# Convolution, differential attention and mixture of experts: input scaled by token tile, a and g in column halves, 16 taps on TensorE

## The chip, the cores and the metric

The kernel runs on one core of a Trainium2 chip. The metric is the device time of one execution in microseconds (us); lower is better. Engines are named as in the profile: PE is TensorE, DVE is VectorE, ACT is ScalarE, POOL is GpSimd, SP is SyncE, which here only issues DMAs.

## What is computed

One layer over 512 tokens of width 1024, in fp32:

```
u = rms_norm(x, norm_mix_g)
a, g, q, k, v = split(u @ w_in, 512 columns each)
c = silu(layer_norm(conv31(a * sigmoid(g)) + conv_b))      # causal, 31 taps, one filter per channel
q, k = rms_norm over 64, with gains                        # 4 heads, 2 maps of 64 each
s_m = q_m k_m / 8 + bias[head, bucket(kpos - qpos)]        # chunked causal mask
p = softmax(s_0) - lam * softmax(s_1);  o = rms_norm(p @ v) * gain * 0.2
h = x + concat(c, o) @ w_out
out = h + moe(rms_norm(h))                                 # 32 experts, top 4 of them per token
```

lam is made of exponentials of two dot products. The softmaxes are per query row.

## The kernel before

Everything is written out by hand, per engine, with semaphores; each engine runs its own list in order. Weights are read in fp32 and multiplied in two parts: ACT copies a chunk of 128 x 2048 to fp32r (`whi`, `hi_front`, L550), DVE subtracts it from the original (`wlo`, `lo_front`, L822), and PE makes three matmuls per product (`split_mm`, L1170 to L1172). The activations u have the same two parts, `uT_hi` (ACT, L557) and `uT_lo` (DVE, L828).

The work comes in these stages.

- **Start.** Four 512 KB tiles of x are loaded. PE makes rows of the relative bias from a one-hot table (L1177, L1178), ACT evicts them (L544), SP stores them to DRAM and reads them back skewed. ACT squares and sums the four tiles, takes one root over all, DVE scales all four (L819), PE turns them (L1184), ACT and DVE evict u in eight blocks, scaled with the gain vector `gmix`, which a small DMA brings (L533).
- **Chunks.** w_in comes in ten 1 MB chunks c of 512 rows x 512 columns, two for each of a, g, q, k, v, through a ring of six slots; SP loads chunk c when chunk c - 6 is used. PE loops `for c in range(10)`, 48 matmuls each. Four chunks of w_out follow. ACT evicts a (L567), applies the sigmoid to g (L574), DVE multiplies (L850). Then DVE does the convolution as 124 passes over 128 x 512, four channel groups by 31 taps (`conv`, L863 and L867), of which 92 are ordered between the splits of chunks 6 to 10 and the scaling of q and k (L875). PE turns q inside chunk 9 and k behind it (L1194); ACT evicts qT, DVE kT (L893).
- **Attention.** 16 units i = (block of 128 queries, head), 4 heads for each of 4 blocks; keys are 128, 256, 384, 512 wide. PE: scores of unit i + 2 (L1242 to L1245, three products for each of two maps), turn of the probabilities (L1318), values of unit i - 1 (L1302). DVE: row maximum (L903), reciprocals, the join of the two maps in two passes (L920, L921), then six taps (`TAPS_BESIDE`) in units 0 to 4. ACT: exponentials, copies; the root and square of o per block (L622, L625). The layer norm of the convolution is threaded in by unit number: means in unit 5 (L1257), centring in 6, variance in 7 (L1264), norm in 8, SiLU in 9, split in 10. From unit 11 on (`FIRST_TILE`) PE adds one tile per unit of the conv half of the output projection to h (eight tiles, j = 0 to 7, DVE adds each, L947); what is left comes behind unit 15. Then o is scaled and turned (L1329) and the attention half of the projection follows.
- **Router and experts.** Logits, top 4, places in a slot table by scatter, then a loop of 32 items with 12 chunks of 1 MB each.

The order round the change is thus the written one. In DVE's list, for instance:

```
lo_front(6); conv(20); lo_front(7); conv(20); lo_front(8); conv(18); qk_scale(0, q_tok)
lo_front(9); conv(18); lo_front(10); conv(16); qk_scale(1, k_tok); lo_front(11)
for h in range(H):
    dve.wait_ge(qkT_done, H + h + 1)
    TS(kT[:, h, :], bank(4 + h), kg, None, ALU.mult).then_inc(kT_evac, 1)
dve.wait_ge(lam_exp, 1)
```

Of the kernel before, what the change touches and what calls it, by code (L numbers as in the profile page):

```python
# [30 lines left out]
P = 128  # L31
S, D = 512, 1024
T, KT = S // P, D // P
DC = 512
# [20 lines left out]
UP, DOWN = 8, 4  # L55

# [20 lines left out]
def build(nc, x, norm_mix_g, w_in, conv_w, conv_b, conv_ln_g, conv_ln_b, q_norm_g, k_norm_g,  # L77
# [3 lines left out]
    with ctx:  # L81
# [12 lines left out]
        c0 = (RING + HI) * CW * 4  # L94
        ident = at("ident", [P, P], F32, c0)
# [69 lines left out]
        att = at("att", [P, 2, 8], F32, c0 + 3584)  # L165

# [39 lines left out]
        def bank(i, n=1):  # L206
# [15 lines left out]
        ss1_done, xs_done, xT_done, uhi_done, u_ready = (  # L222
            sem("ss1_done"), sem("xs_done"), sem("xT_done"), sem("uhi_done"), sem("u_ready"))
# [5 lines left out]
        a_evac, g_sig, conv_in, conv_dve = sem("a_evac"), sem("g_sig"), sem("conv_in"), sem("conv_dve")  # L229
        cw_turned, cw_ready = sem("cw_turned"), sem("cw_ready")  # L230
        qk_evac, v_evac, qk_std, qk_scaled = sem("qk_evac"), sem("v_evac"), sem("qk_std"), sem("qk_scaled")
# [37 lines left out]
        dve_taps = [(c, w) for pair in ((2, 0), (3, 1)) for w in range(TAPS) for c in pair]  # L269
# [7 lines left out]
        FRONT_USES = [sum(c % FRONT_RING == s for c in range(N_FRONT)) for s in range(RING)]  # L277
# [23 lines left out]
        def _(sp):  # L301
            for t in range(T):
                sp.dma_start(h1[:, t, :], x[t * P:(t + 1) * P, :]).then_inc(x_loaded[t], 16)
            for c in range(N_FRONT):
                if c == FRONT_RING:

                    sp.wait_ge(brow_evac, 2 * H)
# [4 lines left out]
                if c >= FRONT_RING:  # L312
                    sp.wait_ge(chunk_used, c - FRONT_RING + 1)
                if c < 10:
                    g, kh = c // 2, c % 2
                    src = w_in[kh * 512:(kh + 1) * 512, g * DC:(g + 1) * DC]
                else:
                    n, kh = W_OUT[c - 10]
                    src = w_out[kh * 512:(kh + 1) * 512, n * 512:(n + 1) * 512]
                sp.dma_start(ring[:, c % FRONT_RING, :].rearrange("p (k n) -> p k n", k=4),  # L320
                             src.rearrange("(k p) n -> p k n", p=P)).then_inc(slot_loaded[c % FRONT_RING], 16)
# [11 lines left out]
            for m in range(2 * UP + DOWN):  # L333
# [4 lines left out]
                if m >= PER_ITEM:  # L338
                    sp.wait_ge(chunk_used, chunk(0, m) - PER_ITEM + 1)
                elif m >= FRONT_RING:  # L340
                    last = max(c for c in range(N_FRONT) if c % FRONT_RING == slot(m))
                    sp.wait_ge(chunk_used, last + 1)
# [29 lines left out]
        def _(pool):  # L372
# [16 lines left out]
            const(nc.gpsimd.memset(eps, EPS))  # L389
# [139 lines left out]
        def _(act):  # L529
# [5 lines left out]
            act.wait_ge(consts, consts_total[0])  # L535

# [3 lines left out]
            act.wait_ge(act_step, T)  # L540
            nc.scalar.activation(rstd1[:, :], ss1[:, :], ACT.Sqrt, bias=eps, scale=1.0 / D).then_inc(ss1_done, 1)
            for h in range(H):
                act.wait_ge(brow_done, h + 1)
                nc.scalar.activation(rows_st[:, h, 0:512], bank(h), ACT.Copy).then_inc(brow_evac, 1)  # L544
                nc.scalar.activation(rows_st[:, h, 512:REL], bank(4 + h)[:, 0:REL - 512], ACT.Copy).then_inc(brow_evac, 1)
            def hi_front(c):
                act.wait_ge(slot_loaded[c % FRONT_RING], 16 * (c // FRONT_RING + 1))
                if c >= HI:
                    act.wait_ge(chunk_used, c - HI + 1)
                nc.scalar.activation(whi[:, c % HI, :], ring[:, c % FRONT_RING, :], ACT.Copy).then_inc(hi_ready, 1)  # L550
# [10 lines left out]
            act.wait_ge(bias_masked, 1)  # L561
            nc.scalar.activation(bias_hi[:, :, :], bias_raw[:, :, :], ACT.Copy).then_inc(bhi_done, 1)
            hi_front(3)

            act.wait_ge(chunk_used, 2)
            for c in range(4):
# [963 lines left out]
```

## Time and profile before

| | us |
|---|---|
| median of 3 runs | 1508.72 (1507.97 to 1511.87) |
| the profiled execution, device time | 1509.68 |
| its span, first to last instruction | 1508.1 |
| PE busy | 1427.4 (95%) |
| DVE busy | 1281.3 (85%) |
| ACT busy | 1000.1 (66%) |
| POOL busy | 257.0 (17%) |

The page's second part cuts the span into 40 slices of 37.7 us, a digit is the busy share in tenths, GB/s what the DMA engines moved:

```profile
PE   7996799939999999999999999999999999999996
DVE  3499865555899999999999999999999999999994
PEclk9998679958999999999999999999999999999998
GB/s 314 99 88 25 1 1 76 233 102 298 275 378 374 382 375 370 365 359 373 381 364 376 374 355 373 372 360 367 385 354 388 361 353 375 378 370 368 369 279 20
```

How to read the rows further down: a row of the timeline is start, length, engine, source line, operation, output<-input, shapes, count, and in brackets how long the engine stood idle before and what released it. Times are from the span's start. In a row of grouped instructions the busy time, mean ns of one and idle time before follow the bar; neighbours overlap, so busy time divided by count is nearer to what one costs than the mean. An fp32 matmul stands as two records. PEclk and the clock column of the windows are the clock granted to PE as a share of 2.4 GHz. A window row is the stretch, its length, then busy time and instructions of PE, weight loads, DVE, ACT and POOL, then clock, DMA share and GB/s.

### The profile page before, as it was taken

Reading aid. Unit: us, or ns where it says so; the run is one execution under the profiler, and the core shown is the slowest. Engines: PE = TensorE matmul, PEld = TensorE weight load, DVE = VectorE, ACT = ScalarE, POOL = GpSimd, SP = SyncE. Lnnn points to the kernel's source line nnn. Section 1 sums busy time; section 2 is a strip of 40 time slices with the busy share of each in tenths; the row PEclk is TensorE's granted clock in tenths of the full one; section 3 lists DMA queues with packets and bytes.
Section 4 is the critical chain, followed back from the end, with each engine's and each line's share of the span. In section 5 each row is a group of like instructions: output and inputs, shape, how many; then the busy total and the mean of one; then the engine's idle time right before and its main releaser. Section 6 shows DMA issues by size and latency. Waiting matters only on the chain.

```text
span 1508.1 us, 19819 instructions
## 1 busy us (share of the span) xinstructions
PE 1427.4 (95%) x6444; PEld 1161.3 (77%) x6444; DVE 1281.3 (85%) x1030; ACT 1000.1 (66%) x943; POOL 257.0 (17%) x279
## 2 busy tenths in 40 slices
PE   7996799939999999999999999999999999999996
PEld 5885447836788888888888888888888888888884
DVE  3499865555899999999999999999999999999994
ACT  5344264424677777777777777777777777777773
POOL 2000000150011122111221111121122111221111
PEclk9998679958999999999999999999999999999998
DMA  9220002657799999999999999999999999999971
GB/s 314 99 88 25 1 1 76 233 102 298 275 378 374 382 375 370 365 359 373 381 364 376 374 355 373 372 360 367 385 354 388 361 353 375 378 370 368 369 279 20
DMA packets 94695, 445.18 MB, mean 295 GB/s; under 512 B 14863, under 2 KB 14879, under 8 KB 61840
## 3 DMA queue, kind: packets, MB, share of 16 engines
q1 hardware_dynamic: 80704, 421.82, 73.7%
q0 software_dynamic: 11392, 17.61, 4.9%
q10 hardware_dynamic: 2576, 5.46, 1.4%
q8 instruction: 13, 0.21, 0.1%
q14 instruction: 10, 0.08, 0.0%
HBM read 439.43 MB, written 22.43 MB: 306 GB/s over the span
## 4 chain that ended last, share of the span: by engine, by line
PE 87%; DVE 9%; DMA 1%; ACT 1%; issue 1%; POOL 0%; ACTq 0%; POOLq 0%
PE psum L1170 25%; PE psum L1172 25%; PE psum L1171 25%; DVE acc L867 5%; PE psum L1418 2%; PE psum L1443 2%; PE psum L1427 2%; PE psum L1242 1%; DVE wlo L822 1%; DMA slot_table<-payload,dest 1%; PE psum L1452 1%; PE psum L1302 1%; PE psum L1360 1%; PE psum L1177 0%; PE psum L1244 0%
## 5 line engine op out<-in xcount | busy, mean ns | idle before, releaser
L1076 DVE TENSOR_TENSOR wlo<-ring,whi 128x2048 fp32r<-128x2048 f32 x384 | 871.8, 2290 | 88.6 <-ACT whi L724 84.8
L724 ACT ACTIVATE whi<-ring 128x2048 fp32r<-128x2048 f32 x384 | 736.9, 1919 | 244.0 <-PE psum L1172 244.0
L1170 PE MATMUL psum<-whi,xT_hi 128*128 128x512 f32 x1024 | 403.2, 394 | 2.8 <-DVE xT_lo L1082 2.8
L1171 PE MATMUL psum<-whi,xT_lo 128*128 128x512 f32 x1024 | 400.2, 391 | 0.0
L1172 PE MATMUL psum<-wlo,xT_hi 128*128 128x512 f32 x1024 | 400.1, 391 | 0.0
L1170 PEld LDWEIGHTS psum<-whi,xT_hi 128*128 128x128 f32 x1024 | 193.4, 189 | 42.8 <-DVE xT_lo L1082 3.6
L1172 PEld LDWEIGHTS psum<-wlo,xT_hi 128*128 128x128 f32 x1024 | 193.2, 189 | 40.4
L1171 PEld LDWEIGHTS psum<-whi,xT_lo 128*128 128x128 f32 x1024 | 193.5, 189 | 39.1
L1170 PE MATMUL psum<-whi,aT_hi 128*128 128x512 f32 x512 | 203.1, 397 | 1.9 <-ACT y_sb L747 1.9
L1172 PE MATMUL psum<-wlo,aT_hi 128*128 128x512 f32 x512 | 200.4, 392 | 0.0
L1171 PE MATMUL psum<-whi,aT_lo 128*128 128x512 f32 x512 | 199.7, 390 | 0.0
L473 POOL DMA_INDIRECT out<-y_sb,slots x32 | 82.3, 2571 | 418.3 <-ACT y_sb L747 404.4
L1170 PEld LDWEIGHTS psum<-whi,aT_hi 128*128 128x128 f32 x512 | 96.6, 189 | 21.1 <-issue 2.2
L1172 PEld LDWEIGHTS psum<-wlo,aT_hi 128*128 128x128 f32 x512 | 96.4, 188 | 20.8
L1171 PEld LDWEIGHTS psum<-whi,aT_lo 128*128 128x128 f32 x512 | 96.7, 189 | 19.4
L867 DVE SCALAR_TENSOR_TENSOR acc<-u_pad,cw_sb,acc 128x512 f32<-128x512 f32 x120 | 80.5, 747 | 0.0
L485 POOL COPY slots_moved<-slots 128x4 int32<-128x4 int32 x30 | 31.8, 1060 | 259.9 <-DMA out<-y_sb,slots 259.9
L464 POOL DMA_INDIRECT xg<-hn_rows,slots x33 | 34.1, 1034 | 237.5 <-PE psum L1418 189.1
L1170 PE MATMUL psum<-whi,uT_hi 128*128 128x512 f32 x160 | 63.1, 394 | 0.8 <-DVE h L947 0.8
L1172 PE MATMUL psum<-wlo,uT_hi 128*128 128x512 f32 x160 | 62.4, 390 | 0.0
L1171 PE MATMUL psum<-whi,uT_lo 128*128 128x512 f32 x160 | 62.3, 390 | 0.0
L740 ACT ACTIVATE aT_hi<-psum 128x512 fp32r<-128x512 f32 x64 | 34.8, 597 | 39.7 <-PE psum L1427 39.7
(236 smaller groups left out, 1378.4 us busy)
## 6 DMA issues: line engine op xcount, KB each, us to landing
ring<-in_w_gate_up SPq DMA_DIRECT2D x256, 1024.0 KB, 7.5
ring<-in_w_down SPq DMA_DIRECT2D x128, 1024.0 KB, 6.7
ring<-in_w_in SPq DMA_DIRECT2D x10, 1024.0 KB, 13.9
ring<-in_w_out SPq DMA_DIRECT2D x4, 1024.0 KB, 5.1
h<-in_x SPq DMA_DIRECT2D x4, 512.0 KB, 5.4
hn_rows<-hn ACTq DMA_DIRECT2D x4, 512.0 KB
out<-h ACTq DMA_DIRECT2D x4, 512.0 KB, 2.6
bias_rows<-rows_st SPq DMA_DIRECT2D x1, 1280.0 KB, 14.9
```

What stands on the lines that cost most here:

```text
L464: pool.indirect_dma_start(out=xg[:, :], out_offset=None, in_=hn_rows, in_offset=bass.IndirectOffsetOnAxis(ap=slots[:, place, 0:1], axis=0) ...
L473: pool.indirect_dma_start(out=out, out_offset=bass.IndirectOffsetOnAxis(ap=slots[:, place, 0:1], axis=0), in_=y_sb[:, :], in_offset=None, ...
L485: COPY(slots_moved[:, :, token], slots[:, 1:5, token]).then_inc(move_step, 1)
L724: nc.scalar.activation(whi[:, hi_of(number), :], ring[:, slot(number), :], ACT.Copy).then_inc(hi_ready, 1)
L740: nc.scalar.activation(aT_hi[:, half * 4:half * 4 + 4, :], bank(6 + half), ACT.Copy, scale=1.0 / ALPHA).then_inc(aT_hi_done, 1)
L867: STT(out=acc[:, c, :], in0=u_pad[:, c, w:w + S], scalar=cw_sb[:, c, w:w + 1], in1=acc[:, c, :], op0=ALU.mult, op1=ALU.add).then_inc(conv_ ...
L1076: TT(wlo[:, slot(number), :], ring[:, slot(number), :], whi[:, hi_of(number), :].bitcast(F32), ALU.subtract).then_inc(lo_ready, 1)
L1170: MM(o, s_hi, m_hi, start=first, stop=False)
L1171: MM(o, s_lo, m_hi, start=False, stop=False)
L1172: return MM(o, s_hi, m_lo, start=False, stop=last)
L1418: ins = nc.tensor.transpose(bank(6 + half)[:, k * P:(k + 1) * P], xg[:, (half * 4 + k) * P:(half * 4 + k + 1) * P], ident[:, :])
L1427: ins = nc.tensor.transpose(bank(6 + half)[:, k * P:(k + 1) * P], act_sb[:, (half * 4 + k) * P:(half * 4 + k + 1) * P], ident[:, :])
```

## The change

- **Start.** The root's table is loaded by a dummy activation; each tile of x gets its own square, root, reciprocal, scaling and turn. PE's bias rows move behind chunk 0 of w_in, into other banks. Chunk 0 waits for u block by block.
- **Chunks 0 to 3** hold all 1024 rows of 256 columns: a left half, g left half, a right half, g right half. The product a * sigmoid(g) is made per 128 channels straight from PSUM, and the taps of channel groups 0 and 1 start after chunk 1.
- **Taps.** 16 of the 31 taps of group 3 become matmuls of a diagonal (ACT builds 16 of 128 x 128 from the identity, into ring slot 5) with the shifted input, four beside each of units 1 to 4; DVE adds their sum. DVE has 108 passes left: 78 ahead of attention, five beside each of units 0 to 5.
- **k** is evicted by ACT behind v, and lambda's exponential is ACT's last step before attention. Chunks 10 and 11 are split beside units (ACT 0 and 1, DVE 7 and 10).
- **Attention.** The scale 1/8 is put on q's gain, the maximum is negated by the reduction, the maps are joined by one pass (p0 + f * p1, f = -lam' * sum0 / sum1) and 1/sum0 is applied when o is evicted, per unit. The transposed probabilities use one bank, o two. Means come all in unit 6, SiLU in 8, split in 9, first tile in 10.

```diff
+        ROW_BANK, U_BANK = (3, 4, 6, 7), (0, 1, 4, 5)
+        FIRST_PE_TAP = TAPS - PE_TAPS
-        MEAN, CENTRE, SQUARE, VARIANCE, DEVIATION, NORM, SILU, SPLIT, FIRST_TILE = 5, 6, 6, 7, 7, 8, 9, 10, 11
-        TAPS_BESIDE = 6
+        MEAN, CENTRE, SQUARE, VARIANCE, DEVIATION, NORM, SILU, SPLIT, FIRST_TILE = 6, 6, 6, 7, 7, 8, 8, 9, 10
+        TAPS_BESIDE = 5
+        PE_TAPS_BESIDE = (0, 4, 4, 4, 4)
+        FRONT_SLOT = [0, 1, 2, 3, 4, 5, 0, 1, 2, 3, 4, 0, 1, 2]
...
-                    sp.wait_ge(brow_evac, 2 * H)
+                    sp.wait_ge(brow_evac, H + 1)
+                if c < 4:
+                    first = (c % 2) * DC + (c // 2) * 256
+                    src, parts = w_in[:, first:first + 256], KT
...
+            nc.scalar.activation(spare, spare, ACT.Sqrt).then_inc(table_set, 1)
             for t in range(T):
                 act.wait_ge(x_loaded[t], 16)
                 nc.scalar.activation(xs[:, t, :], h1[:, t, :], ACT.Square, accum_out=ss1[:, t:t + 1]).then_inc(act_step, 1)
+                nc.scalar.activation(rstd1[:, t:t + 1], ss1[:, t:t + 1], ACT.Sqrt, bias=eps, scale=1.0 / D).then_inc(rstd1_root, 1)
...
+            def diagonals():
+                act.wait_ge(cw_ready, 1)
+                act.wait_ge(chunk_used, 6)
+                for n in range(PE_TAPS):
+                    w = FIRST_PE_TAP + n
+                    nc.scalar.activation(diag[:, n, :], ident[:, :], ACT.Copy,
+                                         scale=cw_sb[:, 3, w:w + 1]).then_inc(diag_ready, 1)
...
             hi_front(9)
-            hi_front(10)
             qk_out(1, k_tok, 4, 8)
-            hi_front(11)
+            diagonals()
...
+            for h in range(H):
+                act.wait_ge(qkT_done, H + h + 1)
+                nc.scalar.activation(kT[:, h, :], bank(4 + h), ACT.Copy, scale=kg).then_inc(kT_evac, 1)
+            act.wait_ge(lam_sum, 1)
             nc.scalar.activation(lam2[:, :], lam2[:, :], ACT.Exp).then_inc(lam_exp, 1)
...
+            def o_out(i):
+                qb, h = units[i]
+                cols = slice(h * DV, (h + 1) * DV)
+                act.wait_ge(pv_done, i + 1)
+                act.wait_ge(inv_ready, i + 1)
+                nc.scalar.activation(o_tok[:, qb, cols], bank(5 + i % 2)[:, 0:DV], ACT.Copy,
+                                     scale=inv_sum[:, i:i + 1]).then_inc(o_evac, 1)
+                nc.scalar.activation(junk[:, cols], bank(5 + i % 2)[:, 0:DV], ACT.Square, scale=inv_sum[:, i:i + 1],
+                                     accum_out=so[:, i:i + 1]).then_inc(o_evac, 1)
...
+            gated(0)
+            gated(1)
+            conv(4)
+            lo_front(4)
+            conv(18)
+            dve.wait_ge(bias_loaded, 16)
+            nc.vector.memset(bias_raw[0:CHUNK, :, S - CHUNK:S], MASKED).then_inc(bias_masked, 1)
+            gated(2)
+            gated(3)
+            lo_front(5)
+            conv(6)
             lo_front(6)
-            conv(20)
+            conv(10)
+            split_bias()
             lo_front(7)
             conv(20)
             lo_front(8)
-            conv(18)
+            conv(6)
             qk_scale(0, q_tok)
             lo_front(9)
-            conv(18)
-            lo_front(10)
-            conv(16)
+            conv(12)
             qk_scale(1, k_tok)
-            lo_front(11)
...
+            conv(2)
             dve.wait_ge(lam_exp, 1)
...
-                link(TS(pd[:, i % 2, 0:nk], prob[:, i % 2, 1, 0:nk], att[:, i % 2, 7:8], None, ALU.mult))
-                STT(out=pd[:, i % 2, 0:nk], in0=prob[:, i % 2, 0, 0:nk], scalar=att[:, i % 2, 6:7],
-                    in1=pd[:, i % 2, 0:nk], op0=ALU.mult, op1=ALU.add).then_inc(pd_ready, 1)
+                STT(out=pd[:, i % 2, 0:nk], in0=prob[:, i % 2, 1, 0:nk], scalar=att[:, i % 2, 7:8],
+                    in1=prob[:, i % 2, 0, 0:nk], op0=ALU.mult, op1=ALU.add).then_inc(pd_ready, 1)
+                nc.vector.reciprocal(inv_sum[:, i:i + 1], att[:, i % 2, 4:5]).then_inc(inv_ready, 1)
...
+            def conv_taps(count):
+                nonlocal tap
+                for n in range(tap, tap + count):
+                    w = FIRST_PE_TAP + n
+                    if n == 0:
+                        pe.wait_ge(conv_in, 4)
+                    pe.wait_ge(diag_ready, n + 1)
+                    ins = MM(bank(7), diag[:, n, :], u_pad[:, 3, w:w + S], start=(n == 0), stop=(n == PE_TAPS - 1))
...
                 if i + 2 < len(units):
                     scores(i + 2)
+                if i < len(PE_TAPS_BESIDE):
+                    conv_taps(PE_TAPS_BESIDE[i])
```

## Rows read from the trace of the kernel before

**Rows 1.** Windows: us, PE, PEld, DVE, ACT, POOL busy (instructions), granted clock, DMA share, GB/s.

```profile
116.00:150.00 34.00, 20.24 (x99) 16.93 (x98) 33.93 (x42) 14.21 (x62) 0.00 (x0) 0.83 0.00 0
```

**Rows 2.** The chain that ended last: start, length, engine, tile, line.

```profile
153.22 0.48 PE psum L1242 x2
187.97 3.78 PE psum L1257 x4
223.98 1.05 PE psum L1242 x2
```

**Rows 3.** Timeline at the start: start, length, engine, line, operation [idle before].

```profile
1.90 0.45 ACTq L533 DMA_DIRECT2D vecs<-in_norm_mix_g  x1
6.60 2.04 PE L1177 MATMUL psum<-oneh,tab_b 32*128 32x512 f32 x2 [6.60 <-DVE tab_b L815]
16.16 1.91 ACT L550 ACTIVATE whi<-ring 128x2048 fp32r<-128x2048 f32 x1
16.33 5.02 PE L1184 MATMUL psum<-ident,xs 128*128 128x128 f32 x32 [0.85 <-ACT rows_st L545]
20.31 5.36 DVE L828 SCALAR_TENSOR_TENSOR uT_lo<-psum,vecs,uT_hi 128x512 fp32r<-128x512 f32 x8
23.18 0.47 PE L1170 MATMUL psum<-uT_hi,whi 128*128 128x512 f32 x1 [1.84 <-DVE uT_lo L828]
```

**Rows 4.** A window at the start; a DMA issue: KB, us to landing.

```profile
4.00:6.00 2.00, 0.00 (x0) 0.00 (x0) 0.17 (x2) 1.17 (x1) 1.29 (x8) 1.00 1.03 387
vecs<-in_norm_mix_g ACTq DMA_DIRECT2D x1, 4.0 KB, 14.2
```

**Rows 5.** Timeline of DVE and ACT in the chunk stage.

```profile
69.70 2.29 DVE L850 TENSOR_TENSOR u_pad<-u_pad,sig_g 128x2048 f32<-128x2048 f32 x1 [8.68 <-ACT sig_g L574]
122.20 0.32 ACT L592 ACTIVATE qk_rstd<-qk_ss,vecs 128x32 f32<-128x32 f32 x1
134.66 2.06 ACT L606 ACTIVATE v_tok<-psum 128x512 f32<-128x512 f32 x4 [1.63 <-PE psum L1172]
```

**Rows 6.** Timeline of PE: q turned, k turned.

```profile
129.97 1.91 PE L1194 MATMUL psum<-ident,q_tok 128*128 128x128 f32 x16
148.39 3.68 PE L1194 MATMUL psum<-ident,k_tok 128*128 128x128 f32 x16 [13.76 <-DVE k_tok L875]
```

**Rows 7.** Groups of DVE by line (the taps); timeline of two units.

```profile
L867 DVE SCALAR_TENSOR_TENSOR acc<-u_pad,cw_sb,acc 128x512 f32<-128x512 f32 x120 | 80.5, 747 | 0.0
162.51 0.42 DVE L903 TENSOR_REDUCE att<-psum 128x2 f32<-128x256 f32 x1
168.00 0.42 DVE L903 TENSOR_REDUCE att<-psum 128x2 f32<-128x256 f32 x1
```

**Rows 8.** Timeline of PE: scores for two maps, then the variance.

```profile
176.35 0.70 PE L1242 MATMUL psum<-kT,qT 64*128 64x256 f32 x2
177.41 0.70 PE L1242 MATMUL psum<-kT,qT 64*128 64x256 f32 x2
199.14 3.59 PE L1264 MATMUL psum<-ln_tmp,inv_dc 128*128 128x512 f32 x8
```

**Rows 9.** Windows in attention.

```profile
153.20:155.50 2.30, 2.28 (x12) 1.77 (x12) 0.81 (x4) 0.00 (x0) 0.00 (x0) 1.00 0.00 0
155.50:174.00 18.50, 16.07 (x45) 10.33 (x44) 16.65 (x38) 5.74 (x20) 0.00 (x0) 0.50 0.00 1
210.00:223.00 13.00, 10.63 (x26) 5.74 (x26) 7.46 (x14) 9.72 (x16) 0.00 (x0) 0.51 0.01 2
```

**Rows 10.** Timeline of PE and ACT at attention's end.

```profile
253.09 2.01 PE L1302 MATMUL psum<-v_tok,pdT 128*128 128x128 f32 x16
257.50 1.28 ACT L666 ACT_TABLE_LOAD   x1
258.80 0.31 ACT L666 ACTIVATE stat<-stat,vecs 128x16 f32<-128x16 f32 x1
261.53 1.91 PE L1329 MATMUL psum<-ident,o_tok 128*128 128x128 f32 x16
```

More of the change, by code:

```diff
@@ L276, in build @@
         units = [(qb, h) for qb in range(T) for h in range(H)]
-        FRONT_USES = [sum(c % FRONT_RING == s for c in range(N_FRONT)) for s in range(RING)]
+        FRONT_SLOT = [0, 1, 2, 3, 4, 5, 0, 1, 2, 3, 4, 0, 1, 2]
+        FRONT_USES = [FRONT_SLOT.count(s) for s in range(RING)]
         def slot(number):
@@ L340, in _ @@
                 elif m >= FRONT_RING:
-                    last = max(c for c in range(N_FRONT) if c % FRONT_RING == slot(m))
+                    last = max(c for c in range(N_FRONT) if FRONT_SLOT[c] == slot(m))
                     sp.wait_ge(chunk_used, last + 1)
@@ L913, in difference @@
                 dve.wait_ge(exp_done, 2 * i + 2)
-                link(nc.vector.reciprocal(att[:, i % 2, 6:8], att[:, i % 2, 4:6]))
-                link(TT(att[:, i % 2, 6:8], att[:, i % 2, 6:8], rlam[:, :], ALU.mult))
+                link(nc.vector.reciprocal(att[:, i % 2, 6:7], att[:, i % 2, 5:6]))
+                link(TS(att[:, i % 2, 7:8], att[:, i % 2, 4:5], att[:, i % 2, 6:7], rlam[:, 1:2], ALU.mult, ALU.mult))
                 if i == 0:
@@ L1216, in _ @@
                         wk = slice(kk * 512, (kk + 1) * 512)
-                        ends = dict(first=(k == 0), last=(k == KT - 1))
-                        if g < 2:
-                            wc = slice(kk * 512 + o * P, kk * 512 + (o + 1) * P)
-                            ins = split_mm(bank(first_bank + o), W_hi[:, wc], W_lo[:, wc], uT_hi[:, k, :], uT_lo[:, k, :], **ends)
-                        else:
-                            ins = split_mm(bank(first_bank + o), uT_hi[:, k, cols], uT_lo[:, k, cols], W_hi[:, wk], W_lo[:, wk], **ends)
+                        ins = split_mm(bank(first_bank + o), uT_hi[:, k, cols], uT_lo[:, k, cols], W_hi[:, wk], W_lo[:, wk],
+                                       first=(k == 0), last=(k == KT - 1))
                     if c == 9 and o == 2:
@@ L1286, in tile_of_conv, with means @@
                 half_rows(bank(7), c, j % T, tile_done if j % T < T - 1 else chunk_used)
-            def last_means():
-                mean_part(3)
-                mean_part(1)
-            beside = {MEAN - 2: lambda: mean_part(2), MEAN - 1: lambda: mean_part(0), MEAN: last_means,
-                      VARIANCE: variance}
+            def means():
+                for c in (3, 2, 0, 1):
+                    mean_part(c)
+            beside = {MEAN: means, VARIANCE: variance}
             scores(0)
```

238 lines of the change are left out of this document (131 added, 107 removed).

## The prediction

> **What bounds the kernel now.** The page's 40 slices come first: from about 340 us on, PE is busy at 9 tenths in every slice. That is the expert loop, which the change does not touch, so all the time in play lies in the first 340 us. There the chain shows one large share that isn't PE: line L867, the taps of the convolution on DVE. The view of windows shows the place. Between 116 and 150 us DVE is busy 33.93 of 34.00 us and PE 20.24 [rows 1]. PE has finished the ten chunks at 134.7, where v's eviction starts, and then stands idle for 13.76 us until DVE has scaled k [rows 5, 6]. DVE scales k late because 92 taps are ordered ahead of it and because it could start them only at 69.70 plus a pass, when both a and g were complete; it had stood idle for 8.68 us before that [rows 5]. Then DVE splits chunk 11 and copies kT, and attention begins on PE at 153.22 [rows 2]. Attention's first units come 5.49 us apart (162.51 to 168.00), of which six taps of 0.67 us take 4.0 [rows 7]. PE works there at the granted clock 0.50, its level of 1.2 GHz [rows 9], and isn't the bound. The means wait for the last tap and start at 187.97; they end at 191.75, and unit 11, with the first projection tile, starts at 223.9 [rows 2, 10].
>
> **The start.** Now PE makes the bias rows first (2.13 us per head, from the first row at 6.60), DVE scales x after all four squares, and the turning of x starts at 16.33; chunk 0 starts at 23.18, when half of uT_lo is there [rows 3]. In the change no bias row stands in the way, x is scaled tile by tile, the square root's table is loaded beforehand, and chunk 0 starts after one block of uT_lo, not after four. Turning 32 blocks costs 5.02 us [rows 3]; the last tile's eight end at about 14. What is late next is the norm's gain vector: issued at 1.90, 14.2 us to landing, so 16.1 [rows 3, 4]. The change leaves its DMA in place. With that, ACT evicts block 0 by 16.8, DVE splits it by 17.5 (5.36/8 = 0.67 us each), and PE then takes three matmuls per block, 0.68 us, just as fast as DVE delivers. The vector may land some us sooner, since the chunks' packets that compete with it are smaller; I take 17.2 for the start, 6.0 earlier. Bounds: 16.0 to 20.5. The far one is this: chunks 0 to 3 are now read in runs of 1 KB instead of 2 KB, which no row here prices. Between an unchanged rate and half of it, chunk 0 would land 0 to 2.7 us later (1 MB at the 387 GB/s of the window from 4 to 6 us, which moved runs of 4 KB and 2 KB) [rows 4]; I take the near end, as 1 KB lies nearest to those.
>
> The Trainium skill, page DMA: Bandwidth & Descriptors, section Specifications, puts the smallest transfer at line rate at 512 B. By that rule the 1 KB runs cost nothing and the far end falls to about 18; the sum keeps both ends.
>
> **The chunk stage on PE.** From 23.18 to 134.66 PE did ten chunks, four small turns (0.36) and q's turns (1.7 of the 1.91) [rows 3, 5, 6], so a chunk is 10.9 us. The new layout has the same 48 matmuls per chunk. The bias rows now stand between chunk 0 and 1: the 2.13 us per head were at half clock (640 columns, four passes, 1.2 GHz), so at 2.4 GHz four heads cost 4.3, and 8.5 at worst. PE ends the chunks at 17.2 + 109.3 + 0.4 + 4.3 + 1.7 = 132.9, 1.8 earlier. Nothing in between stops it: a and g of the first half are there after chunk 1, at 43.8, the sigmoid after 1.3, and the products at 45.9 free banks 0 and 1, which chunk 4 wants at 65.7. The bias store, moved on SP's queue behind the rows' eviction at about 34, goes out over an empty queue, and DVE wants its result only at 63. The loads of later chunks behind it have tens of us to spare.
>
> **DVE and ACT in the chunk stage.** DVE's taps start at 46 instead of 74. In the new order it does 78 taps (52), four products (2.8, a quarter of L850's 2.29 each plus a start), six splits and the bias split at 2.2 (15.4), two scalings of q and k (5.2) and waits some 3 us for the second half of g: 46 + 79 = about 124. The scaling of k is done at 122, before PE is through with chunk 9. ACT ends k's squares 11.0 us after chunk 7 (122.20 against 111.2) [rows 5], which gives 120 and also fits. So the 13.76 us of idling before k's turn go. What is late next is PE itself, then ACT: k's turns 1.7 (16 at full clock, as q's), v's eviction 2.06 from 132.9 on, the four copies of kT after it on ACT, some 2.4, as v's four and a scale more [rows 5, 6]. The scores start at 137.4 instead of 153.2: 15.8 earlier. The 16 diagonals are ACT copies of 128x128; v's four of 128x512 cost 0.52 each [rows 5], so they take at most 8 us, I take 4. They lie behind k's squares at 120, and ACT's next step, qT, comes at 128: chunk 9 hides them. Uncovered they would cost what they take. DVE, in turn, stands idle from 124 to about 139, waiting for lambda's exponential, which ACT now issues last. That idle time is why the 16 taps taken off DVE bring nothing here.
>
> **Attention up to the means.** DVE's unit shrinks from 5.49 to about 4.5: five taps instead of six, and a small scale, a scaling pass and one link fewer. PE now has, in units 1 to 4, four taps more each. A 512-column fp32 product costs 3.59/4 = 0.87 at full clock and 3.78/2 = 1.89 at half [rows 2, 8], so 3.4 or 7.6 per unit. The scores of a 256-wide unit cost 2 x 1.06 at full clock [rows 8], turns and values some 0.6. PE's unit is 5.5 to 6.1, above DVE's 4.5: PE becomes the bound of these units. Units 0 to 5 and the four mean products, now together in unit 6, end 37.1 us after the first scores at full clock; before it was 191.75 - 153.22 = 38.5. The clock stood at 1.00 for 2.3 us after k's turn and then fell to 0.50 for 18.5 us, in which PE had waited 13.76 us and then had little to do [rows 6, 9]. In the changed kernel PE comes from 115 us of dense work, waits some 3 us and is thin until unit 1. I expect a short fall that costs 3.6 (two or three score sets at 2.7 instead of 1.6 and two taps). With it: 40.7, so 2.2 later.
>
> **From the means to unit 11.** Before: 223.9 - 191.75 = 32.2. The square no longer waits behind a late turn (2 us), SiLU is issued one unit sooner and so is the first tile: unit 11 starts with tile 0 already done. Step by step I get 30.9 at full clock, with PE waiting about 2 and 4.5 us for SiLU and the exponentials behind it. That wait was there before too, and the clock was at 0.51 from 210 to 223 [rows 9]. A set of 512-wide scores and part of a tile at half clock add 3.9; I take most of it, 34.0: 1.8 later. One pass of DVE for the join of the two maps instead of two, and the reciprocal behind it, are worth tenths on a chain that PE holds.
>
> **The end of attention.** Units 11 to 15 keep their length, as each has one tile as before. After the last values (254.9) two tiles stood ahead of turning o, at 261.5, and ACT's root at 258.80 after the late split of chunk 13 [rows 10]. Now one tile is left (2.8), and ACT has one head's copy and square (0.8), the table (1.28 at 257.50) and the root (0.31), and DVE about 1.2: 3.7 instead of 6.6, 3.0 earlier. Everything behind (output projection, router, experts) keeps its order and its loads.
>
> **Sum.** -15.8 + 2.2 + 1.8 - 3.0 = -14.8 on a span of 1508.1, that is 1493.3. The profiled execution took 1509.68, so 1494.9; it lies 0.96 above the median 1508.72, so the median is forecast at 1494.
>
> **Rivals.** (a) The clock holds. For it: in the changed kernel PE has less idle time everywhere before unit 9. Then -15.8 - 1.4 - 1.3 - 3.0 = -21.5, 1487. (b) The start is late: 1 KB runs at half the rate, and PE at half clock for the first blocks and for the bias rows, as it was at 6.60 and 16.33. Chunk 0 at 20.5 and bias rows at 8.5 give back 3.3 + 4.2 = 7.5: 1501.5. Against it: the ten chunks ran at 10.9 each from the first on, after 1.84 us of waiting [rows 3]. (c) Slower: PE at half clock through all of attention's first part. Units 1 to 4 then cost 7.6 for taps, 3.75 for scores and 1 for the rest, 12.3 instead of 5.5, which is 27 later against 15.8 + 3.0 won: with the means' 2 x 1.89 more, 1508.7 + 12 = 1521. It turns to the slower side when these units pass 5.5 + 18.8/4 = 10.2 us each. For it: the clock was at 0.50 just here [rows 9]. Against it: PE was then idle or thin, and here the taps themselves fill it. (d) The taps or the new order don't relieve k's turn, because something ahead of it stops DVE (the bias mask, the late half of g): each us of stop is lost only beyond the 11 us between 122 and 133. It would need a stop of over 25 us to take all back: no change, 1508.
>
> **Chances.** Forecast, 1490 to 1498.5: 0.58. (a) 0.22. (b) 0.12. (c) 0.03. (d) and other ways of no change 0.05. A difference under 0.3%, 4.5 us, can't be told from none. Faster by more: 0.92; within: 0.05; slower: 0.03. The range takes in (a) whole and (b) to its middle: 1486 to 1502.
>
> **What would show it.** Chunk 0's first matmul near 17; bias rows at 1.07 us per head after it; v's eviction near 133; k's turn without idle time; DVE idle for some 15 us before the first maximum; first scores near 137; units 1 to 4 about 6 us apart with PE without gaps; the clock near 1.00 there, with a dip before unit 1 and one around unit 9; means ending near 178; the turn of o near 246; an expert loop of equal length. The forecast falls if the units of attention come more than 7 us apart, or if k's turn still waits for DVE.

## The result, and the profile after

The changed kernel took 1506.3 us in the median of 20 runs (1499.39 to 1508.1), against 1509.95 for the kernel before beside it (20 runs, 1507.16 to 1512.09). The ratio is 0.9973, 95% interval 0.9965 to 0.998: 4 us faster, where 15 were forecast. The direction was right, the time lies outside the range of 1486 to 1502.

The profiled execution took 1505.04 (span 1503.4), 4.6 below that of the kernel before. The forecast for it was 1494.9, so 10.1 us have to be found. (The rest of the miss in the median is that this execution lay 1.3 below its median, and that of the kernel before 0.96 above or, by the 20 runs, 0.3 below.)

The page shows the expert loop as before. What there was to win or lose stands in the first eight of the 40 slices:

```profile
PE   6999989939999999999999999999999999999995
DVE  4594865545899999999999999999999999999994
PEclk9999979958999999999999999999999999999998
```

The kernel's windows, placed where it changes behaviour (columns as in [rows 1]):

```profile
116.00:150.00 34.00, 31.29 (x147) 25.63 (x145) 14.89 (x23) 23.34 (x105) 0.00 (x0) 0.91 0.17 62
19.60:24.00 4.40, 4.37 (x10) 3.46 (x11) 4.40 (x7) 4.40 (x5) 0.00 (x0) 0.50 1.10 352
37.80:42.00 4.20, 4.20 (x13) 3.30 (x13) 1.21 (x1) 4.11 (x4) 0.00 (x0) 0.59 0.52 197
143.80:154.50 10.70, 10.66 (x33) 7.94 (x34) 5.90 (x16) 5.46 (x14) 0.00 (x0) 0.51 0.01 2
154.50:160.00 5.50, 5.50 (x14) 2.55 (x13) 5.39 (x14) 0.58 (x5) 0.00 (x0) 0.72 0.00 0
160.00:186.80 26.80, 26.80 (x91) 13.92 (x91) 20.46 (x41) 12.72 (x42) 0.00 (x0) 1.00 0.00 0
200.00:218.00 18.00, 12.85 (x26) 6.14 (x27) 12.33 (x15) 12.54 (x27) 0.00 (x0) 0.55 0.00 0
```

The first line answers [rows 1]: between 116 and 150 us DVE is busy 14.89 us instead of 33.93 and PE 31.29 instead of 20.24. The mechanism of the change does what it says. The lines below it are what the forecast missed. PE counts as busy in nearly all of each of them but the last (12.85 of 18.00 us), and the granted clock is half, or half for most of the time, in five of the six.

The start, timeline of ACT and PE (answers [rows 3]), and the gain vector's DMA (answers [rows 4]):

```profile
14.59 1.91 ACT L562 ACTIVATE whi<-ring 128x2048 fp32r<-128x2048 f32 x1 [3.90 <-DMA ring<-in_w_in]
16.41 2.98 ACT L569 ACTIVATE uT_hi<-psum,vecs 128x512 fp32r<-128x512 f32 x5
19.64 0.76 PE L1214 MATMUL psum<-uT_hi,whi 128*128 128x512 f32 x1 [6.80 <-DVE uT_lo L857]
33.27 1.10 PE L1227 MATMUL psum<-oneh,tab_b 32*128 32x512 f32 x2
vecs<-in_norm_mix_g ACTq DMA_DIRECT2D x1, 4.0 KB, 11.7
```

ACT waits 3.90 us for chunk 0 of the weights. ACT does chunk 0's rounding (1.91 us) ahead of evicting x's turned blocks, so uT is late because of the chunk, and not because of the gain vector, which had landed at 1.90 + 11.7 = 13.6. Chunk 0 then takes 13.4 us, from 19.64 to the turn of the taps at 33.00; before it took 11.1.

From k's turn to the end (answers [rows 2, 5, 6, 8, 10]):

```profile
145.33 0.16 DVE L931 TENSOR_TENSOR vecs<-vecs 128x1 f32<-128x1 f32 x1 [15.88 <-ACT vecs L633]
139.21 1.91 PE L1238 MATMUL psum<-ident,k_tok 128*128 128x128 f32 x16
139.41 2.06 ACT L628 ACTIVATE v_tok<-psum 128x512 f32<-128x512 f32 x4 [1.57 <-PE psum L1216]
143.84 0.72 PE L1312 MATMUL psum<-kT,qT 64*128 64x128 f32 x2 [2.71 <-ACT kT L631]
154.59 5.15 PE L1300 MATMUL psum<-u_pad,diag 128*128 128x512 f32 x8
183.65 3.17 PE L1330 MATMUL psum<-acc,inv_dc 128*128 128x512 f32 x7
211.48 2.07 PE L1312 MATMUL psum<-kT,qT 64*128 64x512 f32 x2 [3.37 <-ACT prob L642]
257.02 1.15 PE L1403 MATMUL psum<-ident,o_tok 128*128 128x128 f32 x7 [0.91 <-DVE o_tok L1011]
```

k's turn no longer waits for DVE; DVE waits 15.88 us before its first instruction of attention. Attention starts at 143.84 (153.22 before), the means at 183.22 (the line above lacks its first record; the chain has 3.45 us of it from 183.38) and end at 186.8, and o is turned at 257.02 (261.53 before). The chain around unit 9 shows who holds PE there (start, length, engine, line):

```profile
201.68 2.30 DVE acc L972
204.01 2.94 ACT ln_tmp L668 x4
206.99 1.90 issue
208.89 1.28 ACT L642
210.67 0.77 ACT prob L642 x3
```

SiLU, the copy behind it, a table load, and only then the exponentials for which scores(12) at 211.48 wait.

Forecast beside measured, in the profiled executions:

| stretch | before | forecast | after | missed by |
|---|---|---|---|---|
| chunk 0 starts | 23.18 | 17.2 | 19.64 | +2.4 |
| first scores | 153.22 | 137.4 | 143.84 | +6.4 |
| first scores to end of means | 38.5 | 40.7 | 43.0 | +2.3 |
| end of means to unit 11's scores | 32.2 | 34.0 | 35.4 | +1.4 |
| unit 11's scores to turn of o | 37.6 | 34.5 | 34.8 | +0.3 |

The last four add up to 10.4, against the 10.1 us to be found; behind the turn of o 0.1 to 0.2 came back. The 6.4 are the late start (2.4), chunk 0's slow first half (2.5 more than 10.9) and a slow chunk 1 (37.77 to 50.40, that is 12.6 instead of 10.9, 1.7), less 0.2 elsewhere.

### The profile page after: what moved, and what is told of

It reads as the page before. It is cut to its first block, busy times and chain, and to the rows that moved or that the text cites. A ratio compares the mean times of both kernels' runs of the same rounds, so it can differ in the third digit from the quotient of the medians.

```text
span 1503.4 us, 19943 instructions
## 1 busy us (share of the span) xinstructions
PE 1433.5 (95%) x6476; PEld 1163.0 (77%) x6476; DVE 1265.5 (84%) x1003; ACT 1008.4 (67%) x971; POOL 254.0 (17%) x278
## 4 chain that ended last, share of the span: by engine, by line
PE 93%; DMA 2%; DVE 2%; ACT 1%; issue 1%; POOL 0%; SPq 0%; ACTq 0%; POOLq 0%
PE psum L1214 27%; PE psum L1216 27%; PE psum L1215 27%; PE psum L1492 2%; PE psum L1517 2%; PE psum L1501 2%; PE psum L1312 2%; PE psum L1300 1%; DMA ring<-in_w_in 1%; PE psum L1314 1%; PE psum L1526 1%; DMA slot_table<-payload,dest 1%; PE psum L1434 1%; PE psum L1374 0%; PE psum L1315 0%
## 5 line engine op out<-in xcount | busy, mean ns | idle before, releaser
L896 DVE SCALAR_TENSOR_TENSOR acc<-u_pad,cw_sb,acc 128x512 f32<-128x512 f32 x104 | 71.1, 745 | 0.4
L767 ACT ACTIVATE aT_hi<-psum 128x512 fp32r<-128x512 f32 x64 | 34.8, 595 | 39.8 <-PE psum L1501 39.8
```

Of the source, the lines that this page charges most:

```text
L767: nc.scalar.activation(aT_hi[:, half * 4:half * 4 + 4, :], bank(6 + half), ACT.Copy, scale=1.0 / ALPHA).then_inc(aT_hi_done, 1)
L896: STT(out=acc[:, c, :], in0=u_pad[:, c, w:w + S], scalar=cw_sb[:, c, w:w + 1], in1=acc[:, c, :], op0=ALU.mult, op1=ALU.add).then_inc(conv_ ...
```

## The experiments

Two theories stand against each other. Theory A: the order of work went as forecast, and the loss is made of two things that I had priced too low: TensorE at its lower level, 1.2 GHz, in four stretches, each behind a pause or thin work, and chunk 0's load. Theory B: PE's taps are dear and DVE's idle time is the waste. (The texts on record before each run letter their own theories anew.) The kernel before differs by 1 to 2 us between chips, so I compare ratios to it on the same chip; for the changed kernel that is 0.9973 in the result above, and 0.9961 (0.9947 to 0.9974) on the one chip where it was run again (g1). A single edit worth under some 2 us is therefore read in the trace, not in the median.

A trace is one execution, and equal code doesn't give equal stretches in it. Nine of the kernels have the same code between the first scores and the end of the means: there the stretch took 41.6 us in e4 and e8, and 43.0 to 43.1 in the changed kernel, g1, e3, e5, e6, e10 and e11. A difference of under 1.5 us in this stretch is therefore not an edit's for certain.

### The load of chunk 0

Small DMAs of GpSimd behind chunk 0:

```diff
+            pool.wait_ge(slot_loaded[FRONT_SLOT[0]], 16)
             pool.dma_start(slot_table.rearrange(...
```

> One wait added on GpSimd: its small DMAs (empty slots, taps, norm vectors, router) are issued only when chunk 0 of the weights has landed; the bias rows stay at 32 rows. Theory S (these DMAs, whose packets are small, take the DMA engines' time from chunk 0): chunk 0 lands at 12.9 or earlier instead of 14.6, its first matmul is at 18 or earlier instead of 19.6 (if the gain vector, whose load runs in the same stretch, is no later), and the whole is 1.5 to 3 us shorter. Rival (chunk 0 takes its 11.7 us because of its 1 KB runs or of x's load ahead of it): it lands at 14.6 as before and the time is that of the changed kernel. If a small load is then late, a wait for it appears at the bias rows or the q norm.

Runs of 2 KB:

```diff
-                    first = (c % 2) * DC + (c // 2) * 256
-                    src, parts = w_in[:, first:first + 256], KT
+                    src, parts = w_in[(c // 2) * 512:(c // 2 + 1) * 512, (c % 2) * DC:(c % 2 + 1) * DC], 4
```

> Chunks 0 to 3 are loaded as half the rows by 512 columns (runs of 2 KB) instead of all rows by 256 columns (1 KB); the matmuls read the ring as before and so multiply the wrong elements (a and g are not the reference's). Theory (the 1 KB runs make chunk 0 late, my forecast took them as free): chunk 0 lands 1.5 to 2.5 us earlier, near 12.5. Rival (run length costs nothing here): it lands within 0.3 us of 14.6, and the start is unchanged.

ACT's rounding of chunk 0, first with the small DMAs late, then its counterpart with runs of 2 KB:

```profile
12.60 1.91 ACT L563 ACTIVATE whi<-ring 128x2048 fp32r<-128x2048 f32 x1 [2.05 <-DMA ring<-in_w_in]
```

```profile
13.90 1.91 ACT L561 ACTIVATE whi<-ring 128x2048 fp32r<-128x2048 f32 x1 [3.36 <-DMA ring<-in_w_in]
```

ACT starts this at 14.59 in the changed kernel. Holding back eleven small DMAs (0.48 MB beside x's and the chunk's 3 MB) is worth 2.0 us, the run length 0.7. Chunk 0's first matmul moved from 19.64 to 17.64 in the first, and the ratio was 0.9945 (0.9931 to 0.9959). In the second it moved only to 18.94, since ACT then waited for the gain vector, which landed after 14.4 us. Its ratio, 0.9964 (0.995 to 0.9978), can't be told from the changed kernel's. Both expectations of that run missed: 0.7 us lies between the 0.3 and the 1.5 that they had named. So the small DMAs were the cause that I had not thought of, and the run length is a small one. The Trainium skill, page DMA: Bandwidth & Descriptors, section Queues, rings and completion order, says that each DMA engine takes turns between its queues, packet by packet; the 2.0 us here agree with that. They don't show it, though: the eleven DMAs' bytes alone, at the 244 to 371 GB/s moved between 4 and 14 us, are by my estimate 1.3 to 2.0 us of load, whatever the packets. The rule weighed ahead, of the Trainium skill, page DMA: Bandwidth & Descriptors, section Specifications (512 B are enough for line rate), holds to within those 0.7 us.

### The bias rows

One-hot table and bias table on 128 partitions, 96 of them zero, so that the eight matmuls use all rows. They take the same 1.08 us per head.

```diff
-        oneh = at("oneh", [BUCKETS, REL], F32, up + 43008)
-        tab_b = at("tab_b", [BUCKETS, H, P], F32, up + 45568)
+        oneh = at("oneh", [P, REL], F32, up + 43008)
+        tab_b = at("tab_b", [P, H, P], F32, up + 45568)
...
+            for a, b in ((32, 64), (64, 128)):
+                nc.gpsimd.memset(oneh[a:b, :], 0.0)
+                nc.gpsimd.memset(tab_b[a:b, :, :], 0.0)
...
```

In the first run (e4) these memsets stood ahead of GpSimd's small DMAs; its aim was the height of the rows alone.

> The changed kernel with the bias rows computed from tables of 128 partitions, 96 of them zero, instead of 32: the same eight matmuls, same columns. Theory A (a matmul with 32 rows doesn't keep the clock up, so the clock stands at 0.5 for 3.7 us after the bias rows, in chunk 1): the clock stays at 1.0 through chunk 1, which takes 10.9 instead of 12.8 us, the time falls by 1.9 us. Theory B (the clock falls there after the small turns and the waits between the rows, whatever their height): chunk 1 stays at 12.8 us and the time the same.

It gave more than I had expected, 1498.19 us, ratio 0.9934 (0.9921 to 0.9947), and its trace showed why: the memsets had also delayed the small DMAs by 3 us, and chunk 0 was there at 12.88. So I separated the two; in the next run the memsets stand behind those DMAs.

> The bias rows' matmuls work on 128 rows, 96 of them zero, as in the run e4, but the zeros are written by GpSimd after its small DMAs, so that these are issued as early as in the changed kernel. Theory R (the height of the bias rows' matmuls sets the clock after them): the stretch behind the rows is at a granted clock of 1.00, chunk 0 starts at 19.6 as in the changed kernel, first scores 1.5 to 2 us earlier than in the changed kernel (142), and about 2 of e4's 8 us come back. Theory S (what e4 gave came from chunk 0's earlier load and from where the clock then fell): within 1 us of the changed kernel.

The window behind the rows, in that run:

```profile
38.00:42.00 4.00, 4.00 (x19) 3.31 (x18) 2.05 (x1) 3.20 (x3) 0.00 (x0) 1.00 0.75 291
```

Chunk 0 starts at 19.58, the clock behind the rows is 1.00 instead of 0.59, v's eviction moves from 139.41 to 136.79, first scores to 141.21. Ratio 0.9943 (0.9929 to 0.9956), and the trace bears out theory R. Over the profiled executions of the changed kernel and its variants, the clock in 38:42 was below 1.00 in eight of ten with the rows on 32 partitions (0.50 to 0.83; e1 and e8 had 1.00 with the same code up to there), and 1.00 in all six with them on 128. The closest pair is e3 and e10: the rows run from 32.43 to 37.00 in e3, on 32 partitions, and from 32.40 to 36.99 in e10, on 128, and the clock in 38:42 is 0.65 and 1.00. The matmuls last equally long and follow each other as closely, so what differs is the number of rows they use.

### PE's pause before chunk 0

```diff
             for t in range(T):
                 pe.wait_ge(xs_done, t + 1)
+                for k in range(KT * 2 if t == T - 1 else 0):
+                    nc.tensor.transpose(bank(k % KT)[:, t * P:(t + 1) * P], xs[...], ident[:, :])
```

> The turns of x's last tile are made three times instead of once (16 more of 128x128 each 0.16 us), ahead of the real ones, so that TensorE stands idle for about 3 to 4 us before chunk 0 instead of 6.8. Theory (the half clock in chunk 0's first half follows TensorE's idling before it, and costs 2.5 us): the granted clock in 19.6:24 is over 0.5 by a good deal, chunk 0 takes 11 to 12 us instead of 13.4, and the time is 1 to 2.5 us shorter, as long as the first matmul stays at 19.6. Rival: the clock is 0.50 there however long the idling was, and nothing changes.

```profile
19.60:24.00 4.40, 4.40 (x13) 3.49 (x14) 4.40 (x8) 4.40 (x5) 0.00 (x0) 0.61 1.10 351
```

PE's pause fell from 6.80 to 3.64 us, the clock in 19.6:24 rose from 0.50 to 0.61, and chunk 0 took 12.7 us instead of 13.4. Median 1501.58, ratio 0.9958 (0.9945 to 0.9972), against 0.9961 for the changed kernel on the same chip. That is the direction of the theory, but not proof of it: in other traces chunk 0 took 12.5 us behind a pause of 6.01 (e10), 13.6 behind 3.50 (e4) and 12.6 behind 2.85 (c1). The length of the pause alone doesn't set the clock in chunk 0. Only the last combination below, f1, got rid of the fall.

### The first part of attention

Three matmuls of 512 columns between v's eviction and the wait for kT, into a bank that is free then:

```diff
+            pe.wait_ge(v_evac, T)
+            filler(3)
             pe.wait_ge(kT_evac, H)
-            pe.wait_ge(v_evac, T)
```

> The changed kernel with three extra 512-column fp32 matmuls on PE between v's eviction and kT's, into a bank that scores(1) overwrites; their result is unused. Theory A (the first scores and the first two taps run at half clock because PE waits 2.7 us for kT and was thin in k's turn; at full clock they are 5 to 6 us cheaper): the window from the first scores to 154 us shows clock 1.0, the scores of units 0 to 3 take 1.6 instead of 2.7 us, and the time falls by 3 to 5.5 us. Theory B (the clock falls in any case in that stretch because the score sets are small and wait on the exponentials): the clock is 0.5 from some us later on, gain under 1.5 us; if the three matmuls aren't hidden, 0.5 slower.

First scores stayed at 143.70, and the stretch behind them, two windows of this run:

```profile
144.00:149.00 5.00, 5.00 (x28) 3.69 (x26) 2.73 (x10) 2.65 (x12) 0.00 (x0) 1.00 0.00 0
149.00:154.00 5.00, 5.00 (x13) 2.64 (x13) 4.93 (x12) 2.52 (x5) 0.00 (x0) 0.66 0.01 3
```

28 matmuls in 144:149, where the changed kernel made 16 at clock 0.50. The means end at 182.4, 38.7 us after the first scores instead of 43.0, and below the 41.6 to 43.1 of every kernel without an edit there. So theory A holds in its direction: the half clock in this stretch hangs on what PE does while it waits for kT, and costs time. The size of some 4 us is that of one execution, the fastest of five (1498.3, median 1501.48). The four combinations below have the same three matmuls, and there the clock falls all the same, some 4 us behind the first scores; the stretch takes 40.1 (c1), 42.4 (c2), 40.7 (c3) and 40.7 us (f1). Ratio 0.9957 (0.9944 to 0.997), not told from the changed kernel's. I tried theory B in two ways. First, DVE makes 24 taps more in its idle time:

```diff
-            conv(2)
+            conv(26)
             dve.wait_ge(lam_exp, 1)
```

> The changed kernel, with 24 more taps ordered ahead of DVE's wait for lambda's exponential, where it stood idle for 15.9 us; six taps are left for the units. Theory A (PE is the bound of attention up to the means; DVE's taps hide beside it): DVE's units get 3.3 us shorter and nothing else moves, first scores to the end of the means stays 42.8 us within 0.5, time unchanged within 1 us. Theory B (the chain through DVE sets the pace, PE only looks busy): four units 3.3 us shorter each, the means end 8 to 13 us sooner, and the time falls by as much.

The stretch from first scores to the end of the means took 41.8 us instead of 43.0, ratio 0.997 (0.9959 to 0.9981). The microsecond in the trace is no more than e4 and e8 show without the edit, and there is nothing in the median. Theory B's forecast of 8 to 13 us is out: PE holds that stretch. Second, without PE's taps at all (no diagonals, 124 taps on DVE, 100 of them ahead of attention):

> The changed kernel without any tap on PE: all 124 are DVE's again, 100 of them ahead of attention (22 more in its idle stretch), 24 beside units 0 to 4, no diagonals. Theory A (the 16 taps are what makes PE the bound in units 1 to 4): PE loses 15.3 us of work there (4.95 and three times 3.44), the units follow DVE at about 4.8 us instead of PE's 5.9, even at half clock, so the means end 4 to 6 us sooner and the time falls by 4 to 6 us. Theory B (the order of the dependencies round unit 6, not the taps, makes this part long): change under 1.5 us. A third way: a PE that is thinner stays at half clock, 3.75 + 1 per unit, and the means and the scores of units 7 and 8 at half clock too: the gain shrinks to 1 or 2 us.

```profile
144.00:180.00 36.00, 35.52 (x93) 22.13 (x92) 25.93 (x62) 19.00 (x58) 0.00 (x0) 0.50 0.00 1
```

The stretch takes 40.5 us instead of 43.0, ratio 0.996 (0.9947 to 0.9973): the third way of that text, not the 4 to 6 us of its first. Sixteen fp32 products of 512 columns less, and it is hardly shorter: without them the clock stays at 0.50 from 144 to 180, although PE counts as busy in 35.52 of the 36.00 us. With them it was at 1.00 from 160 on. The taps on PE, 15.3 us of work by that text, pay for most of themselves by the clock that they bring.

### Units 9 and 10

SiLU, split and first output tile back to units 9, 10, 11:

```diff
-        MEAN, CENTRE, SQUARE, VARIANCE, DEVIATION, NORM, SILU, SPLIT, FIRST_TILE = 6, 6, 6, 7, 7, 8, 8, 9, 10
+        MEAN, CENTRE, SQUARE, VARIANCE, DEVIATION, NORM, SILU, SPLIT, FIRST_TILE = 6, 6, 6, 7, 7, 8, 9, 10, 11
```

> SiLU, the split into halves and the first output tile are put back to units 9, 10 and 11 (they are in 8, 9 and 10 in the changed kernel). Theory (SiLU with its table load stands ahead of the exponentials of unit 10, so scores(12) wait 3.4 us for them): that wait goes, end of means to first matmul of unit 11 33 us or less instead of 35.4, time 1 to 3 us shorter. Rival (the work of the last output tiles then runs into the end of attention, as they did before the change): what is gained in unit 9 is lost behind unit 13, the turn of o is at 257 as now or later.

```profile
207.87 2.07 PE L1312 MATMUL psum<-kT,qT 64*128 64x512 f32 x2
217.48 1.12 PE L1312 MATMUL psum<-kT,qT 64*128 64x512 f32 x2 [1.54 <-ACT prob L642]
258.40 1.75 PE psum L1403 x16
```

(The last line is one of the chain.) The wait of scores(12) goes, scores(13) get one of 1.54 us instead, and the turn of o is at 258.40, later than in the changed kernel, because a tile stands ahead of it again. Ratio 0.9962 (0.9949 to 0.9976). That is the rival of the text on record: what is gained in unit 9 is lost at the end. Seven matmuls more around unit 9 (two behind unit 8, one and four in unit 9) leave the order as it is:

```diff
+                if i == 9:
+                    filler(1)
                 pe.wait_ge(pd_ready, i + 1)
...
+                if i == 8:
+                    pe.wait_ge(std_done, 1)
+                    filler(2)
+                if i == 9:
+                    filler(4)
```

> Seven more matmuls on TensorE into a bank that nobody reads then: two behind unit 8 and five around unit 9, where TensorE waits for the maps joined by VectorE and for scores(12). Theory (the half clock in 200:218 is a consequence of TensorE's waits there and costs 2 to 4 us, which I had not counted): the granted clock in 200:218 rises from 0.55 to over 0.8 and the end of means to the first matmul of unit 11 is 33 us or less instead of 35.4. Rival (what ends there last is ScalarE's chain SiLU, copy, table load, exponentials, and the clock is beside it): the clock rises, the length stays at 35 us, the time that of the changed kernel.

```profile
209.15 1.12 PE L1316 MATMUL psum<-kT,qT 64*128 64x512 f32 x2 [0.90 <-ACT prob L642]
200.00:218.00 18.00, 15.74 (x56) 8.38 (x56) 12.79 (x19) 12.28 (x26) 0.00 (x0) 1.00 0.00 0
```

The clock is 1.00 instead of 0.55 and scores(13) start at 216.34. From the end of the means (184.5) that is 31.9 us instead of 35.4; ratio 0.9936 (0.9921 to 0.995). The theory came out, though scores(12) wait for ScalarE's exponentials all the same: what they wait for did not change, what they and the first tile cost did (pairs of scores at 1.05 instead of 2.00 us). Of the ten other traces with PE's taps, SiLU in unit 8 and nothing added here, nine have 35.3 to 35.7 us for this stretch and c1 has 37.7, so the 3.5 us stand clear of what equal code shows.

### Together

> Three edits together: bias rows on 128 rows (with the zeros written ahead of the small DMAs), the small DMAs behind chunk 0, three matmuls between v's eviction and the wait for k's. By the runs of each alone: chunk 0's first matmul at 17.7, v_tok at 136.3, first scores 140.7, first scores to end of means 39 (instead of 42.8), so means end at 179.7 and the whole is 1495 (11 us below the changed kernel). Rival (the gains overlap, since a row of stretches at full clock ends in the same fall later): 1498, the time of the rows alone.

> c1 and two more: VectorE does 24 more taps before the first maximum, and SiLU, the split and the first output tile are back in units 9, 10 and 11. If each keeps what it gave alone (1 and about 3 us, the latter less what the output tiles lose at the end): 1492 to 1494. If not: the time of c1.

> c1, the 24 taps of VectorE, and the seven matmuls of e8 instead of SiLU's move. If the clock in units 9 and 10 is worth 2 to 4 us: 1491 to 1493. If only ScalarE's chain ends there: the time of c1 less 1 us at most.

On one chip: c1 1499.24 us, 0.9931 (0.9914 to 0.9949); c2 1498.05, 0.9932 (0.9919 to 0.9945); c3 1494.83, 0.9907 (0.9893 to 0.9921). All three missed their expectations, by 4 us, by 4 and by 2. The same window of c1 and of c3:

```profile
200.00:218.00 18.00, 13.82 (x39) 8.64 (x40) 9.47 (x15) 8.99 (x19) 0.00 (x0) 0.57 0.00 0
200.00:218.00 18.00, 15.73 (x52) 8.58 (x52) 10.89 (x18) 11.60 (x26) 0.00 (x0) 0.91 0.00 0
```

In c1's trace the means start at 176.41, 6.8 earlier than in the changed kernel, but the turn of o only 4.4 earlier, at 252.60. From the end of the means to unit 11's scores it took 37.7 us, more than the changed kernel's 35.4: the clock was 0.57 in 200:218, as before, and 0.87 in 180:200, where it had been 1.00. So the gain met the fall later, as its rival said. c3 shortens that fall and takes 35.1 us there, 2.6 less than c1, but not e8's 31.9; c2, with SiLU's move in place of the seven matmuls, keeps the clock at 0.59. The gains of single edits don't add up.

Last, c3 with the last tile's turns made twice (f1), and the changed kernel beside it (g1):

> The best so far (rows on 128 rows, small DMAs behind chunk 0, three matmuls before the first scores, 24 taps more on VectorE there, seven matmuls around unit 9) and 8 more turns of x's last tile. If idling before chunk 0 sets the clock in it (0.74 in 19:24 in that kernel): 0.5 to 1.5 us less than the best, 1493.5 to 1494.5 on the same chip; if not, its time, 1494.8.

> The changed kernel as it is, beside the two others on the same chip: 1505 to 1506, 0.997 of the kernel before. Theory (whether the clock falls behind the bias rows on 32 rows differs from run to run, and spreads the times by 2 us and more): its times spread over 4 us or more, while a kernel with the rows on 128 spreads over less.

```profile
17.95 0.47 PE L1218 MATMUL psum<-uT_hi,whi 128*128 128x512 f32 x1 [2.57 <-DVE uT_lo L861]
19.00:24.00 5.00, 5.00 (x24) 4.14 (x23) 5.00 (x7) 4.25 (x4) 1.75 (x3) 1.00 1.14 271
```

In f1 the pause before chunk 0 is 2.57 us, the clock in the chunk 1.00, and chunk 0 takes 11.1 us, as before the change (12.7 in c3, at 0.74). c1 had a pause of 2.85 us and fewer turns ahead of it, and took 12.6; which of the two made the difference is not shown. f1 took 1492.95 us (1491.08 to 1494.5), ratio 0.9898 (0.9883 to 0.9913), 9.2 less than the changed kernel's 1502.17 (1499.71 to 1503.21) on the same chip and 15.1 less than the kernel before. That is as much as the forecast's gain, reached by edits that give PE work nobody needs, hold back loads and use idle rows. The changed kernel itself came out 3 us below its expectation of 1505 to 1506, f1 0.5 below its own. My expectation on the spread failed too: the changed kernel's times spread over 3.5 us, those of f1 over 3.4, so the fall behind the bias rows doesn't explain the spread between runs.

## Why the prediction missed

The order of the work came out as forecast. What failed is the price of TensorE's clock in four stretches and of one load: the sum had two of the falls (in chunks 0 and 1) and the small DMAs at nothing, and the other two falls too low. Term by term:

- **Relief of k's turn: right.** k was scaled at 128.1 (forecast 122), PE came to its turn at 139.21, and 15.88 us of idle DVE stand where some 15 were forecast. The diagonals (4.79 us, ScalarE, from 125.3) lay hidden. Rival (d) is out.
- **The start, 17.2: mis-sized by 2.4.** The step named the gain vector as the last to arrive. It landed at 13.6; chunk 0 came last, at 14.6, and ScalarE's 1.91 us on it stand ahead of uT. I had bounded this load by its own run length alone (rival (b)), which measured 0.7; 2.0 were GpSimd's small DMAs beside it, which the sum had put at nothing.
- **"A chunk is 10.9": failed for two of ten.** Chunk 0 took 13.4 (f1: 11.1 with 2.57 us instead of 6.80 of pause before it), chunk 1 12.6 (11.0 with the rows on 128 partitions). My argument against rival (b), that the ten chunks ran at 10.9 from the first on, held for a kernel that came to chunk 0 after a wait of 1.84 us behind 5 us of turning [rows 3]; here it waited 6.80. That the longer wait is the reason is likely, not shown (see e3 and f1). The bias rows themselves cost 4.5, as forecast (4.3).
- **First scores to end of means, 40.7: mis-sized by 2.3.** The "short fall" of 3.6 was one of about 5.9, if the 37.1 at full clock are right: clock 0.51 for 10.7 us and 0.72 for 5.5. The place was rightly seen (behind a wait of 3 us, with thin work), its price was not; PE as the bound of units 1 to 4 was right: their taps on PE start at 154.59, 162.02, 167.91 and 173.80, that is 7.4 us apart once, at the end of the fall, and then 5.9. (The 0.87 us of a product at full clock is 3.59/4 = 0.90; that is 0.1 us per unit.)
- **Means to unit 11, 34.0: mis-sized by 1.4.** The waits came at 1.8 and 3.4 us; the clock at 0.55 covers 18 us instead of the one set and part of a tile that I priced. e8 got back 3.5 of it, c3 against c1 2.6.
- **End of attention, -3.0:** the measured stretch from unit 11 on fell by 2.7.
- **Rivals.** (a), the clock holds, did not happen; f1, with the most of it restored, gained 15.1 of (a)'s 21.5 us. (b) named the start, and had its cause in part: the run length was small and the small DMAs were not in it, but it had PE at half clock for the first blocks. It also had half clock in the bias rows, where it did not come; it came behind them. (c) did not happen: half clock lasted some 14 us (143.8 to about 157.6) and not through units 1 to 4.

The range was too narrow for this. Four falls of the clock and one late load each went against me by 1.4 to 2.5 us, and I had let them in at nothing or at the lower end of their prices, one by one. What stays open: why the clock rises from 160 on with PE's taps and not without them, when PE is busy by the records in both; what keeps it up in chunk 0 in f1; and where the changed kernel's run-to-run spread comes from.

## What to carry to other kernels

When a bottleneck engine is freed of a long wait, list every remaining pause of TensorE and every stretch of thin work, and price what follows at half clock as one end of the range; here four such stretches took back 8 of the 15 us forecast. No pause length served as a limit here: the clock was down behind 2.71 us before the first scores, and up behind 2.57 before chunk 0 in f1. Small DMAs that nobody needs early belong behind the first load on which the start hangs. Where TensorE must wait anyway, a few full-height matmuls into a free bank can cost less than the clock that they keep (e8, e9, f1). But a fall that is avoided in one place can come back a few us later (c1), so such edits have to be measured together.

## What the runs showed that I had not expected

- A busy TensorE can run at half clock for 36 us: 35.52 us busy of 36.00, clock 0.50 (e2), with scores on 64 rows and small turns.
- Matmuls on 32 partitions at full clock were followed by a fall in eight of ten executions; the same matmuls on 128 partitions, with zeros in 96, in none of six.
- 0.48 MB in small DMAs delayed a 1 MB load by 2.0 us.
- More work made a stretch shorter: seven unneeded matmuls (e8) took 3.5 us off the stretch around them.
- Equal code gave different falls of the clock in different executions: behind the bias rows the clock was 0.57 in the changed kernel and 1.00 in e1 and e8, which are the same kernel up to there.
